# Attention over one 128-wide product for two heads, and an order mask for the last 66 keys only

**Profile.** One profiled execution on the slowest core, in us unless ns is written; L12 is line 12 of the kernel. 1 busy time (PEld: TensorE's weight loads), 2 busy tenths in 40 slices (PEclk: granted clock), 3 DMA queues, 4 the chain that ended last, 5 costly groups with the idle time before them and its releaser, 6 DMA issues.

```text
span 531.7 us, 10153 instructions; the slowest of 8 cores (512.9 to 531.7 us)
## 1 busy us (share of the span) xinstructions
PE 500.9 (94%) x4280; PEld 476.9 (90%) x4280; DVE 280.6 (53%) x503; ACT 170.7 (32%) x289; POOL 146.3 (28%) x171
## 2 busy tenths in 40 slices
PE   0799999999998999999989999999999999999996
PEld 0589999999997999999977888899999989999984
DVE  3873696585435153345564334289643323337893
ACT  4453544353433523232223223111123020005470
POOL 3533131212289686999460000000000000000000
PEclk9999999999998999999996568699999999999999
DMA  8906344544544346543572000160079996898860
GB/s 246 332 8 163 102 133 120 159 118 117 121 112 108 120 125 195 166 147 95 181 147 79 1 2 2 46 233 1 2 247 340 340 316 261 287 294 269 304 233 20
DMA packets 32186, 83.63 MB, mean 157 GB/s; under 512 B 12091, under 2 KB 12091, under 8 KB 32141
## 3 DMA queue, kind: packets, MB, share of 16 engines
q1 hardware_dynamic: 25904, 79.96, 47.8%
q10 hardware_dynamic: 5693, 1.15, 1.2%
q0 software_dynamic: 544, 1.87, 1.1%
HBM read 81.62 MB, written 1.36 MB: 156 GB/s over the span
## 4 chain that ended last, share of the span: by engine, by line
PE 84%; DVE 8%; ACT 3%; DMA 2%; issue 1%; ACTq 1%; SPq 0%; DVEq 0%
PE ps L638 23%; PE ps L1062 13%; PE ps L694 10%; PE ps L999 7%; PE ps L828 3%; PE ps L926 2%; DMA x_in<-in_x_t 2%; PE ps L953 2%; PE ps L1085 2%; PE ps L809 2%; PE ps L1087 2%; PE ps L881 2%; PE ps L966 2%; PE ps L937 2%; PE ps L872 2%; DVE h L1453 1%
## 5 line engine op out<-in xcount | busy, mean ns | idle before, releaser
L638 PE MATMUL ps<-h_hi,w_hi 128*128 128x268 f32 (+1 forms) x384 | 83.1, 298 | 0.5 <-DVE conv_out L1559 0.3
L587 POOL TENSOR_TENSOR w_lo<-ring,w_hi 128x1024 fp32r<-128x1024 f32 x24 | 57.9, 2415 | 84.9 <-ACT w_hi L1110 84.3
L638 PE MATMUL ps<-h_lo,w_hi 128*128 128x268 f32 (+1 forms) x384 | 79.1, 288 | 0.0
L638 PE MATMUL ps<-h_hi,w_lo 128*128 128x268 f32 (+1 forms) x384 | 79.0, 287 | 0.0
L694 PE MATMUL ps<-h_own,ring 128*128 128x66 f32 (+1 forms) x576 | 68.2, 272 | 0.0
L694 PEld LDWEIGHTS ps<-h_own,ring 128*128 128x128 f32 x576 | 67.4, 192 | 0.0
L638 PEld LDWEIGHTS ps<-h_hi,w_hi 128*128 128x128 f32 x384 | 60.6, 191 | 1.0 <-issue 0.4
L638 PEld LDWEIGHTS ps<-h_lo,w_hi 128*128 128x128 f32 x384 | 60.6, 191 | 0.0
L638 PEld LDWEIGHTS ps<-h_hi,w_lo 128*128 128x128 f32 x384 | 60.5, 190 | 0.0
L1559 DVE SCALAR_TENSOR_TENSOR conv_out<-ps,prm,conv_out 128x528 f32<-128x528 f32 x48 | 36.8, 767 | 35.2 <-ACT conv_out L1172 34.1
L1062 PE MATMUL ps<-h_n,late 128*128 128x96 f32 x256 | 28.9, 275 | 0.0
(11 more groups left out here) (304 smaller groups left out, 956.7 us busy)
## 6 DMA issues: line engine op xcount, KB each, us to landing
ring<-in_w_units SPq DMA_DIRECT2D x86, 512.0 KB, 5.7
late<-in_w_units SPq DMA_DIRECT2D x8, 2048.0 KB, 10.3
m_mem<-in_w_units SPq DMA_DIRECT2D x4, 2048.0 KB, 10.5
v_mem<-in_w_units SPq DMA_DIRECT2D x4, 1536.0 KB, 8.6
x_in<-in_x_t SPq DMA_DIRECT2D x4, 528.0 KB, 7.9
x_t_blocks<-tri_solved SPq DMA_DIRECT2D x6, 96.0 KB, 3.4
sel_raw<-in_selects POOLq DMA_DIRECT2D x1, 512.0 KB, 10.5
small_raw<-in_w_small SPq DMA_DIRECT2D x1, 384.0 KB, 11.8
```

The lines of the kernel that those rows point to most:

```text
L587: nc.gpsimd.tensor_tensor(w_lo[:, u % 2, :], ring[:, slot, :], w_hi[:, u % 2, :].bitcast(F32), ALU.subtract).then_inc(sem("w_lo"), 1)
L638: mm = nc.tensor.matmul(out[:, half, :], a(s, k), x[:, k, HALO - halo + half * HL:HALO + (half + 1) * HL], start=start and n == 0, stop=st ...
```

**Old kernel.**

| what | value |
|---|---|
| time, median of 3 runs | 530.84 us (527.85 to 531.56) |
| span of the profiled execution, slowest core | 531.7 us |
| spans of the eight cores | 512.9 to 531.7 us |
| TensorE (PE) busy | 500.9 us, 94% of the span |
| VectorE (DVE) busy | 280.6 us, 53% |
| ScalarE (ACT) busy | 170.7 us, 32% |
| GpSimd (POOL) busy | 146.3 us, 28% |
| TensorE's share of the chain that ended last | 84% |

**Computes.**

```python
F = jnp.cumsum(log_f, axis=1)                       # per head, over the tokens
s = jnp.einsum('bqhd,bkhd->bhqk', q_blk, kp) * scale
s = s + F_blk[..., :, None] - Fk[:, :, None, :]     # the decay between query and key
mask = (kpos[None, :] <= qpos[:, None]) & key_valid[None, :]
p = jax.nn.softmax(jnp.where(mask, s, NEG_INF), axis=-1)
out = jnp.einsum('bhqk,bkhd->bqhd', p, vp)          # 8 heads of 64
```

**Patch.** The weights of two heads are put side by side, 132 columns per tile of 88 keys, and one product with the 128 value columns of both heads weighs them; it also computes each head's values under the other's weights, which are not read. ScalarE copies the two wanted quarters out for each pair of heads, and the next pair's product waits for that. `prob_t` grows, so GpSimd clears two of four buffers that share the memory later, and ScalarE's third exponential waits for an earlier store. The mask's last row, which hides the unused slots in front, is loaded into 32 partitions and added to the negated decay sums; the mask proper is loaded, copied and multiplied for the last 66 keys only, in the second half. Products that only keep TensorE running use 256 columns beside the attention's result.

```diff
-        mask_raw = own_root[0:OWN, :, :].rearrange("p k t -> p (k t)")
-        mask_r = n_hl[0:TP, :]
+        mask_raw = own_root[0:OWN, 0, :]
+        mask_r = n_hl[0:TP, 0:OWN]
...
-            for buf in (k_d, resid, u_new, v_b):
-                if buf is v_b:
-                    pool.wait_ge(sem("prob_turned"), FOX_HEADS - 2)
+            for buf in (resid, u_new, k_d, v_b):
+                if buf in (k_d, v_b):
+                    pool.wait_ge(sem("prob_turned"), FOX_HEADS - 2 if buf is k_d else FOX_HEADS)
...
                     nc.tensor.matmul(o, fq_head[:, h, :], fk[:, h // 2, at], start=True, stop=False)
-                    nc.tensor.matmul(o, sel_r[:, h, 0:OWN], nf_hl[:, at], start=False, stop=False)
-                    mm = nc.tensor.matmul(o, ident_r[:], mask_r[:, at], start=False, stop=True)
+                    mm = nc.tensor.matmul(o, sel_r[:, h, 0:OWN], nf_hl[:, at], start=False, stop=half == 0)
+                    if half:
+                        mm = nc.tensor.matmul(o[:, HL - OWN:], ident_r[:], mask_r, start=False, stop=True)
...
-            def weigh_values(h):
-                pe.wait_ge(sem("prob_t"), h + 1)
-                r0 = FOX_DIM * (h % 2)
-                o = ps[r0:r0 + FOX_DIM, 3, (h // 2) * OWN:(h // 2) * OWN + WIDE]
+            def weigh_values(b):
+
+                pe.wait_ge(sem("prob_t"), 2 * b + 2)
+                if b:
+                    pe.wait_ge(sem("fox_taken"), b)
                 for t in range(NT):
-                    mm = nc.tensor.matmul(o, v_tok[:, t, h * FOX_DIM:(h + 1) * FOX_DIM],
-                                          prob_t[:, h % 2, t * OWN:t * OWN + WIDE], start=(t == 0), stop=(t == NT - 1))
+                    mm = nc.tensor.matmul(ps[:, 3, 0:2 * OWN], v_tok[:, t, b * P:(b + 1) * P],
+                                          prob_t[:, b % 2, t * 2 * OWN:(t + 1) * 2 * OWN], start=(t == 0),
+                                          stop=(t == NT - 1))
...
-            beside_fox = ps[:, 3, FOX_BLOCKS * OWN + OWN_PAD:512]
+            beside_fox = ps[:, 3, 256:512]
...
-                        if half:
-                            pe.wait_ge(sem("prob_ready"), FOX_HEADS)
+                        pe.wait_ge(*((sem("prob_ready"), FOX_HEADS) if half else (sem("fox_taken"), 1)))
...
-                if 0 <= n - 3 < FOX_HEADS:
-                    weigh_values(n - 3)
+                if 0 <= n - 4 and n % 2 == 0:
+                    weigh_values((n - 4) // 2)
...
+                act.dma_start(unseen, mask[OWN - 1:OWN, :].broadcast_to([R_GRP, L])).then_inc(sem("unseen"), 16)
...
-                act.dma_start(mask_raw, mask).then_inc(sem("mask_loaded"), 16)
+                act.dma_start(mask_raw, mask[:, O0:]).then_inc(sem("mask_loaded"), 16)
...
-                if h >= 3:
+                if h == 2:
+                    act.wait_ge(sem("tri_stored"), 32)
+                elif h >= 3:
...
-                if h >= 2:
-                    act.wait_ge(sem("weighed"), h - 1)
-                nc.scalar.copy(prob_t[0:T, h % 2, 0:NT * OWN], ps[0:T, 2, 0:NT * OWN]).then_inc(sem("prob_t"), 1)
+                if h >= 4:
+                    act.wait_ge(sem("weighed"), h // 2 - 1)
+                there = prob_t[0:T, h // 2 % 2, :].rearrange("p (t s q) -> p t s q", t=NT, s=2)[:, :, h % 2, :]
+                nc.scalar.copy(there, ps[0:T, 2, 0:NT * OWN].rearrange("p (t q) -> p t q", t=NT)).then_inc(sem("prob_t"), 1)
+
+            def take_weighed(b):
+                act.wait_ge(sem("weighed"), b + 1)
+                for side in range(2):
+                    rows = slice(side * FOX_DIM, (side + 1) * FOX_DIM)
+                    mm = nc.scalar.copy(fox_o[rows, b, :], ps[rows, 3, side * OWN:(side + 1) * OWN])
+                mm.then_inc(sem("fox_taken"), 1)
...
-                if n == FOX_HEADS + 2:
-                    act.wait_ge(sem("weighed"), FOX_HEADS)
-                    nc.scalar.copy(flat(fox_o), ps[:, 3, 0:FOX_BLOCKS * OWN]).then_inc(sem("fox_taken"), 1)
+                if n >= 4 and n % 2 == 0:
+                    take_weighed((n - 4) // 2)
...
-                nc.vector.tensor_scalar(nf_sum[:], f_sum[:], -1.0, None, ALU.mult).then_inc(sem("f_tile"), 1)
+                dve.wait_ge(sem("unseen"), 16)
+                nc.vector.scalar_tensor_tensor(nf_sum[:], f_sum[:], -1.0, unseen, ALU.mult, ALU.add
+                                               ).then_inc(sem("f_tile"), 1)
```

More of the change, by code:

```diff
@@ L318, in build_trunk @@
                 p_rec = sb(attention, "p_rec", [OWN, FOX_HEADS])
-                prob_t = sb(attention, "prob_t", [TP, 2, NT * OWN + OWN_PAD])
+                prob_t = sb(attention, "prob_t", [TP, 2, NT * 2 * OWN])
                 prob = sb(attention, "prob", [OWN, 3, L])
@@ L353, in build_trunk @@
         stat = m_mem[0:S_END, 4 * L:5 * L]
-        f_sum, nf_sum = (m_mem[0:R_GRP, i * L:(i + 1) * L] for i in (5, 6))
+        f_sum, nf_sum, unseen = (m_mem[0:R_GRP, i * L:(i + 1) * L] for i in (5, 6, 7))
         m_t = m_mem[0:T, :].rearrange("p (h c j t) -> p h c j t", h=2, c=NT, j=HH)
@@ L560, in _ @@
                 if place == V_PLACE and not LAST_THERE[n]:
-                    sp.wait_ge(sem("fox_taken"), 1)
+                    sp.wait_ge(sem("fox_taken"), FOX_BLOCKS)
                 there = UNIT_PLACES[place][:, 0:len(units) * UNIT].rearrange("p (u w) -> p u w", w=UNIT)
@@ L963, in growth @@
                 elif half:
-                    pe.wait_ge(sem("fox_taken"), 1)
+                    pe.wait_ge(sem("fox_taken"), FOX_BLOCKS)
                 for j in range(HH):
```

**Forecast.** The prediction took TensorE to set the end of the attention stage; 4.3 us from weighing and 1.5 us from the mask made 5.8 us off 530.84 us, giving 525.0 us, range 517 to 531 us.

**Effect.** New time over old: 1.0105, so slower.

| | before | after |
|---|---|---|
| time, median of 21 runs each | 532.64 us | 537.52 us |
| after / before | | 1.0105 (95% interval 1.006 to 1.0151) |
| slowest core's span in the profiled execution | 531.7 us | 533.2 us |
| fastest core's span in the profiled execution | 512.9 us | 508.9 us |
| PE busy, slowest core | 500.9 us | 500.2 us |

The account below looks back on a forecast made before the run.

Parts of the forecast that it names:

- weighing two heads in one product: Attention stage, weighing of values: 24 products with 132 columns replace 48 with 96, from 13.7 to 9.4 us, 4.3 us less.
- the mask: Attention scores: the first of each head's two full-width mask products is gone, at most 1.8 us saved, 1.5 us estimated.
- the mask product that remains: Attention scores: each head's second mask product, cut to 66 columns, was counted as saving nothing because its weight load stays.
- What leaves TensorE's queue there comes off the time: Attention stage, about 283 to 341 us: TensorE sets the end, so the 5.8 us removed shorten the kernel.
- The forecast's rival: Attention stage: lighter score products leave the clock low throughout, adding 13.5 us, 538.5 us in all; slower by over 1%: 0.08.
- the second stretch of the stage: Later attention stage, slowest core: 25 us at clock 0.77 hold 19.3 us of full-speed work, 38.5 us at 0.50.
- Hidden as forecast: Attention stage: ScalarE's copies per pair, their wait, the extra row load and later buffer clearing lie beside TensorE work, costing nothing.

**Why the prediction was wrong.**

The forecast was 525.0 us (517 to 531), faster; measured were 537.52 us, a ratio of 1.0105 (1.006 to 1.0151). It started from 530.84 us for the kernel before, which took 532.64 us beside the changed one; 1.8 us of the distance come from there.

**The main cause.** Chiefly with the mask product cut from the scores (each head's products of query and key, decay and mask), TensorE's clock, once down to its lower level, 1.2 of 2.4 GHz, often stayed there for the whole attention stage, and the kernel's time is that of the slowest of eight cores. In the profiled executions the slowest core's time at the lower clock in this stage went from 45.5 to 60.2 us. That pair shows 2 us of a loss of about 5; that it happens more often fits the rest. Cores with a mean clock of 0.945 or less were 2 of 336 in the kernel before (in 2 of 42 executions, from sets of runs with medians of 529.18 to 529.98 us) and 47 of 144 after, at least one in each of the 18 executions counted. The mask part of the change alone (added row, mask for the last 66 keys, values weighed head by head) made the kernel 2% slower (539.66 us, ratio 1.0196, 1.0122 to 1.0271).

**The work removed: right, sized a little high.** The forecast took 5.8 us off TensorE's queue, 4.3 us for weighing two heads in one product and 1.5 us for the mask. Compared at the same clock (0.91), the stage is 5.0 us shorter, and at equal low time (37.7 and 37.8 us, cores 0 before and 5 after) 4.6 us (69.8 against 65.2 us); the fastest core ends 4 us earlier (508.9 against 512.9 us). Two heads are weighed in 1.40 us where one took 1.13 (2.75 and 2.11 us at the lower clock): 0.9 to 1.5 us a pair, 3.4 to 5.9 us for the four. For the mask product that remains the forecast counted no saving, as its weight load stays; it fell from 0.22 to 0.05 us at the lower clock.

**The step that failed: "What leaves TensorE's queue there comes off the time".** It held the slowest core's clock as it was. In the profiled executions the stage lost 5.4 us of work (its length at full speed) on the slowest core, 50.6 to 45.2 us, and gained 14.7 us at the lower clock, which cost half of that, 7.4 us: 2 us longer, not 5.8 us shorter.

**The other side was named and weighed too lightly.** The forecast's rival, that lighter score products leave the clock low for the whole stage, gave 538.5 us; the median came within 1.0 us of it. A loss of over 1% was given a chance of 0.08. The row that should have raised it was there: on the slowest core the clock was at 0.50 while the profile counted TensorE as busy for all of 33.00 us, so being busy in this sense was not what kept the clock up, and what brought it back had to be asked before taking any of it away. The rival's price, 13.5 us, was worked out from the second stretch of the stage, 25 us at a clock of 0.77; in the profiled executions the added low time cost 7.4 us, and the kernel before came out 1.8 us slower than the base, so the agreement of the sum is partly luck.

**Why it is the scores.** Take the first fall of a core's clock, where it came between 278 and 285 us. In the three kernels that have the shortened scores and nothing behind them (the changed kernel, the mask part alone, 24 added products elsewhere) the clock was back within 4 us in none of 19 cores. In the four that have the whole mask or added products behind the scores it was back in 19 of 30; one profiled execution each, with the products behind the changed kernel's scores two. These 24 products, whose results are not read, took the cores with a mean clock of 0.945 or less to 2 of 112 and the ratio to the kernel before to 0.9961 (0.9898 to 1.0023), against 1.0105 (1.006 to 1.0151) without them; 24 such products in the rounds in which no values are weighed left 10 of 32 such cores, with a ratio of 1.0253 (1.0139 to 1.0368). The two differ in grouping too (six times four products, four times six), so that place and size of a group are not told apart. Nor is the length of the scores all of it: with the products behind them, three cores of a profile fell again near 298 us and stayed low for 41 us through the scores of two more heads.

The Trainium skill (TensorE: Matmul & The Clock Gate, What's actually happening) says that TensorE's clock has two states, 1.2 and 2.4 GHz, that the lower one is the default, and that activity of TensorE releases it. The two states agree with the windows, at 0.50 and up to 1.00; what the profile calls busy is not that activity here, as the 33.00 us busy at 0.50 show.

**Hidden as forecast.** The copies per pair, the waits for them and the later clearing show no cost on TensorE: its waits in the stage are 1.3, 1.3 and 0.4 us on the slowest core after, against 1.2, 1.2 and 0.4 us on the fastest before, none of them at the weighing.

**Open.** With the whole mask put back, weighing by pairs still had 8 of 80 cores at a mean clock of 0.945 or less and took 534.32 us (ratio 1.0054, 1.0002 to 1.0106). It takes 3.4 to 5.9 us off and yet is 0.5% (2.9 us) slower, so by these numbers, as an estimate, it too costs 6 to 9 us of clock; whether through the rounds that now weigh nothing was not tried. How many cores count as low there hangs on the limit: at 0.955 they are 26 of 80, against 53 of 144 in the changed kernel and 23 of 336 before. The mask part alone and the products in the rounds without weighing have four executions each.

**What to carry to other kernels.**

Where the granted clock of a stage differs between cores that run the same program, a saving in TensorE's work there is two forecasts: the work at an equal clock, read from cores of equal clock, and the time at the lower clock on the slowest core. Look for what TensorE did just before the clock rose, and count a change that shortens this as a risk of its own, not as a saving. With several cores the metric takes the worst of them: the mean core ended 1.1 us earlier (520.5 against 521.6 us, the executions counted above, from different sets of runs), and the time was 1% longer.

**What the runs showed of the hardware.**

A TensorE that the profile shows without a gap can stay at half clock: on the two slowest cores of the changed kernel the engine was busy for 58.00 of 58.00 us at 0.50, and the kernel with 24 more products in the rounds without weighing had 67.0 us low in a stage of 81.7 us.

The same program falls into few patterns: in the executions of the changed kernel counted here most cores' spans are near 510, 522 or 533 us, at mean clocks near 0.985, 0.960 and 0.938. The cores start alike (the first score product between 264.1 and 267.8 us) and end the rest alike (190.7 to 191.9 us behind the stage, in the profiled execution); nearly all the difference lies in the stage between, 52.9 to 75.7 us long.
